# Attention in a two-layer diffusion backbone: order of the score products, and reciprocals of the softmax sums written wide and transposed

## The chip, the cores and the metric

The kernel runs on one NeuronCore of a Trainium2 chip. The metric is device time of one execution in microseconds; the figure for a kernel is the median of its runs. TensorE (PE) does matrix products and transposes, VectorE (DVE) and ScalarE (ACT) work elementwise and along rows, GpSimd (POOL) copies here, SyncE (SP) starts transfers.

## What is computed

Two layers over 256 context and 1024 latent rows of width 1024, all in float32. Each layer has a token mixer (two kinds of attention, gated and merged) and a mixture of experts. The change touches the attention alone:

```python
# windowed, 8 query heads on 2 key heads, sink logit in the softmax
p = sink_softmax(jnp.concatenate([s_loc, s_ctx], axis=-1), sink)   # 3*128 banded + 256 context keys
o = (jnp.einsum('bnkgqs,bnskd->bnqkgd', p[..., :384], vw)
     + jnp.einsum('bnkgqc,bckd->bnqkgd', p[..., 384:], v_c))
# latent (MLA), 8 heads, dense over 256 context + 1024 latent keys
s = jnp.einsum('bqhd,bkhd->bhqk', qn, kn) + jnp.einsum('bqhd,bkd->bhqk', qr, kr)
p = jax.nn.softmax(s * MLA_SCALE, axis=-1)
o = jnp.einsum('bhqk,bkhd->bqhd', p, v)
```

Latent queries see 1280 keys in the latent attention and 640 in the windowed one. Context queries (layer 0 only) see the 256 context keys.

## The kernel before, in words

The attention goes over pairs of 128-row query tiles; a pair has 8 steps n, and one step handles three softmaxes of 128 queries: latent head A, windowed heads W (two heads, one for each key head) and latent head B. A full step (latent queries) and a context step differ in the number of keys. Each layer has 4 pairs of latent tiles, so 32 full steps, and layer 0 has one context pair of 8 steps ahead of them.

Every engine has its own program of the same steps, written out by hand, and waits on counting semaphores.

TensorE (`pair`, with `weave`, which takes one piece of each of two lists by turns) does in step n:

- score products of A for step n+1, three chunks of keys (512, 512 and 256 wide, line 849), woven with the transposes of W's probabilities of step n (groups of 4, 4 and 2 blocks; helper `tr`, line 693)
- transposes of B's probabilities (4, 4, 2), woven with the window's score products of step n+1: `main`, two 512-wide products that each use half the rows of the array (line 827), then `ext`, two 128-wide ones (lines 834, 835)
- `outputs`: probabilities times values, for W (line 900) and for A and B (line 907), each on half the array's columns, then four products that spread the four reciprocals over 64 rows each (line 913): a column of `stat`, read as 64 equal columns, times the identity
- score products of B for step n+1, woven with the transposes of A's probabilities

The first group of B's transposes and the last go to PSUM bank 7, the middle one to bank 6. The last may start only when VectorE has copied the first out, and `outputs` needs ScalarE's copy of the middle one.

VectorE (`pair` in its program) does in step n: `maxima` of A for n+1 (a reduce for each chunk, line 1689, then one over the three results, line 1691, whose semaphore starts ScalarE's exponential, line 1330) with the copy of W's first transposed group in between (line 1700); `divisors` (an addition at line 1537, the reciprocal at line 1735); the copy of B's first transposed group (1700); `masked` for n+1 (lines 1717 and 1721); `results`, which multiplies the outputs by the reciprocals (1537); `maxima` of B for n+1 with the copy of A's first group. ScalarE does the exponentials (1330 latent, 1322 windowed), the copies of the other transposed groups (1340) and the copy of the reciprocal rows (1348). POOL copies the window's keys of a tile to fixed places (lines 2177 to 2183). SyncE loads the queries and the edges of the mask; it waits on the counts of score products and window maxima.

A line such as 693 or 1537 is a helper's, so several uses share it.

Of the kernel before, what the change touches and what calls it, by code (L numbers as in the profile page):

```python
# [14 lines left out]
P = 128  # L15
# [69 lines left out]
def build(nc, a, out):  # L85

    with ExitStack() as ctx:
# [14 lines left out]
        PS = ctx.enter_context(nc.psum_tensor("PS", [P, 8, 512], F32))  # L102

        def at(off, *dims):
            n = int(np.prod(dims))
            assert off + n <= WORDS, (off, dims)
            v = arena[:, off:off + n]
            if len(dims) == 1:
                return v
            names = "abcd"[:len(dims)]  # L110
            return v.rearrange(f"p ({' '.join(names)}) -> p {' '.join(names)}", **{c: d for c, d in zip(names, dims)})


        ident = at(0, P)
# [4 lines left out]
        stat = at(384, 96)  # L119
# [3 lines left out]
        O = R + RING * SLOT  # L123
# [47 lines left out]
        kwm = at(R + 19712, 2, 512)  # L171
        kwz = at(R + 20736, 2, 2, P)
# [2 lines left out]
        qMt = at(O + 19584, 2, MH, P)  # L175
        qWt = at(O + 16768, 2, 4, P)
        mxc = at(480 + 2, 2, 3)

        hTr = at(O, KD, TOK)
        mrgT = at(O + 10240, KD, TOK)  # L180
# [161 lines left out]
        def pd_count(l, lp, n, k):  # L342

            return of(l, lp, 0, 24) + n % 8 * 3 + k

        def last_copy(lp):

            return 6 if lp is not None else 3

        def sM_count(l, lp, n, part, ci):  # L350

            full = lp is not None
            return of(l, lp, 16, 48) + n % 8 * (6 if full else 2) + (part == "B") * (3 if full else 1) + ci + 1
# [9 lines left out]
        def stat_at(n):  # L363

            o = 32 + 24 * (n % 2)
            return dict(negM=o, negW=o + 2, sums=o + 4, es=o + 8, tot=o + 10, rc=o + 12)

        def peeled(eng, n, body):

# [315 lines left out]
        def _(pe):  # L685
# [26 lines left out]
            for l in range(DEPTH):  # L712
                s = L[l]
# [98 lines left out]
                def scores(p, lp, n, part):  # L812


                    u, c, N = n // 4 % 2, n % 4, p * 8 + n
                    full = lp is not None
                    b = score_set(part, n)
                    if part == "W":
                        def main():
                            if full and c == 0:  # L820
                                pe.wait_ge(*s("kw", (lp * 2 + u + 1) * 4))
                            if later(N):
                                pe.wait_ge(*s("pM", 2 * N))
                            for g in range(2):
                                r = slice(g * WD, (g + 1) * WD)
                                if full:
                                    pe.matmul(PS[:, b + 2 * g, :], qWt[r, u, c, :], kwm[r, u, :], start=True, stop=True)  # L827
                                else:
                                    m = pe.matmul(PS[:, b + 2 * g, 0:CTX], qWt[r, u, c, :], kaT[r, 0:CTX], start=True, stop=True)
                            if not full:  # L830
                                m.then_inc(s["sW"], 1)

                        def ext():
                            pe.matmul(PS[:, b + 1, 0:P], qWt[:, u, c, :], kwz[:, u, 0, :], start=True, stop=True)
                            pe.matmul(PS[:, b + 1, 384:512], qWt[:, u, c, :], kwz[:, u, 1, :], start=True, stop=True).then_inc(s["sW"], 1)  # L835
                        return [main, ext] if full else [main]
                    h = 2 * c + (part == "B")
                    nk = TOK if full else CTX

                    def some(i):  # L840
                        if i == 0 and part == "A":
                            if c == 0:
                                pe.wait_ge(*s(f"q_in{u}", (p + n // 8) * 32 + 32))
                            if later(N):
                                pe.wait_ge(*s("mxW", 2 * N))
                        if i == 0 and part == "B":
                            pe.wait_ge(*s("pM", 2 * N + 1))
                        cn = min(512, nk - i * 512)
                        pe.matmul(PS[:, b + i, 0:cn], qMt[0:MQ, u, h, :], kT[0:MQ, h, i * 512:i * 512 + cn], start=True, stop=True).then_inc(s["sM"], 1)  # L849
                    return [lambda i=i: some(i) for i in range((nk + 511) // 512)]  # L850

                def transposes(p, lp, n, part, prev=None):

# [29 lines left out]
                def outputs(p, lp, n):  # L883

                    u, c, N = n // 4, n % 4, p * 8 + n
                    full = lp is not None
                    if full:
                        pe.wait_ge(*s("pt_d", pd_count(l, lp, n, 2)))
                        pe.wait_ge(*s("pt_a", pa_count(l, lp, n, 5)))
                    else:  # L890
                        pe.wait_ge(*s("pt_a", pa_count(l, lp, n, 2)))

                    def half(g):
                        return slice(g * 64, (g + 1) * 64)
                    nw = 5 if full else 2
                    for i in range(nw):
                        for g in range(2):
                            kt = (i, i - 1 if i else 4)[g] if full else i
                            v = va[:, kt, half(g)] if kt < 2 else vw[:, u, kt - 2, half(g)]
                            pe.matmul(PS[half(g), 6, 0:P], v, PT[:, 20 + g * nw + i, :], start=i == 0, stop=i == nw - 1)  # L900
                    pe.wait_ge(*s("pt_a", pa_count(l, lp, n, last_copy(lp))))
                    if full:
                        pe.wait_ge(*s("pt_d", pd_count(l, lp, n, 3)))
                    nm = 10 if full else 2
                    for kt in range(nm):
                        for g in range(2):
                            pe.matmul(PS[half(g), 6, P:2 * P], V[:, kt, half(2 * c + g)], PT[:, place("AB"[g], n, kt), :], start=kt == 0, stop=kt == nm - 1)  # L907
                    pe.wait_ge(*s("rc", N + 1))
                    rc = stat_at(n)["rc"]
                    for j in range(2):  # L910
                        for g in range(2):
                            col = stat[:, rc + 2 * j + g:rc + 2 * j + g + 1].to_broadcast([P, 64])
                            m = pe.matmul(PS[half(g), 6, (2 + j) * P:(3 + j) * P], col, ident, start=True, stop=True)  # L913
                    m.then_inc(s["pv"], 1)

                def weave(xs, ys):
# [159 lines left out]
                if l == 0:  # L1076
                    for t in range(TT):
# [3 lines left out]
                        if t == TC + 3:  # L1081
                            pe.wait_ge(*s("aff", 1))
                            for i in range(TC):
                                m = tr(PS[0:E, 6, 32 + i * P:32 + (i + 1) * P], affc[:, i, :])
# [21 lines left out]
                for i in range(4):  # L1106
                    m = tr(PS[0:32, 7, i * P:(i + 1) * P], affp[:, TC + 2 * i:TC + 2 * i + 2, :])
# [427 lines left out]
        def _(dve):  # L1535
# [12 lines left out]
            for v in range(2):  # L1548
                m = TTR(modT[:, 0, v, 0:2, :].rearrange("p a b -> p (a b)"), PS[:, 7, :].rearrange("p (j r) -> p j r", r=32)[:, :, v], bcol, ALU.add)
# [51 lines left out]
            for l in range(DEPTH):  # L1601
# [74 lines left out]
                def maxima(p, lp, n, part, between):  # L1676

                    st, b, g = stat_at(n), score_set(part, n), "AB".index(part)
                    neg = stat[:, st["negM"] + g:st["negM"] + g + 1]
                    if lp is None:  # L1680
                        dve.wait_ge(*s("sM", sM_count(l, lp, n, part, 0)))
                        between()
                        dve.tensor_reduce(neg, PS[:, b, 0:CTX], AX.X, ALU.max, negate=True).then_inc(s["mxM"], 1)  # L1683
                        return
                    for i in range(3):
                        if i == 1:
                            between()
                        dve.wait_ge(*s("sM", sM_count(l, lp, n, part, i)))
                        dve.tensor_reduce(mxc[:, g, i:i + 1], PS[:, b + i, 0:min(512, TOK - i * 512)], AX.X, ALU.max)  # L1689
                    dve.drain()  # L1690
                    dve.tensor_reduce(neg, mxc[:, g], AX.X, ALU.max, negate=True).then_inc(s["mxM"], 1)
# [35 lines left out]
                def divisors(p, n):  # L1727

                    N, st = p * 8 + n, stat_at(n)
                    dve.wait_ge(*s("tot", N + 1))  # L1730
                    dve.wait_ge(*s("pM", 2 * N + 2))
                    dve.wait_ge(*s("pW", 2 * N + 2))
                    TTR(stat[:, st["sums"]:st["sums"] + 2], stat[:, st["sums"]:st["sums"] + 2], stat[:, st["tot"]:st["tot"] + 2], ALU.add)
                    dve.drain()
                    dve.reciprocal(stat[:, st["rc"]:st["rc"] + 4], stat[:, st["sums"]:st["sums"] + 4]).then_inc(s["rc"], 1)

                def results(p, t0, n):

# [580 lines left out]
```

## Time and profile before

| | us |
|---|---|
| median of 3 runs | 4268.57 (4267.29 to 4273.97) |
| span of the profiled execution | 4263.3 |
| TensorE busy | 4066.0 (95%) |
| VectorE busy | 1886.4 (44%) |
| ScalarE busy | 1060.4 (25%) |

No device time of its own is shown for the profiled execution beside its span; the span counts from its first instruction to its last, and the median of the runs lies 5.3 us above it. In the timeline a row is a group of instructions of one line that follow each other on one engine: start, time from the first's start to the last's end, how many, and in brackets the idle time ahead of it and what ended it. Products overlap their successors, so the step from one row's start to the next row's start tells the cost, not the time in the row. Each float32 product of this kernel is two TensorE instructions, each transpose one.

### The profile page before, as it was taken

What the parts mean: (1) busy time and instruction counts of PE and PEld (TensorE: products, weight loads), DVE (VectorE), ACT (ScalarE), POOL (GpSimd) and SP (SyncE); (2) the same over time, 40 slices, a digit from 0 to 9 for tenths busy, and PEclk for the clock granted to TensorE, in tenths of its full rate; (3) what the DMA queues carried; (4) which work ended last, traced back from release to release, by engine and by line L of the source; (5) the groups of instructions that cost most, each with busy time, mean ns of one, the idle gap of its engine ahead of it and who ended that gap; (6) DMA issues with size and microseconds to landing.
All of it is one profiled execution on the core that took longest, in us unless ns stands there. A gap on an engine that the chain in (4) does not pass through costs nothing.

```text
span 4263.3 us, 78607 instructions
## 1 busy us (share of the span) xinstructions
PE 4066.0 (95%) x31758; PEld 2869.3 (67%) x31758; DVE 1886.4 (44%) x4143; ACT 1060.4 (25%) x2431; POOL 248.7 (6%) x261
## 2 busy tenths in 40 slices
PE   8999999999999799999999999999999987999995
PEld 4555767655544588888886555777644446999995
DVE  2235666532235443333334444666533355444445
ACT  1225555400012111111112323555410120110101
POOL 0000000000000011111111000000000000101012
PEclk9999999999999899999999999999999988999997
DMA  5111000322245798888886221000211437999995
GB/s 206 54 54 46 15 15 16 93 77 88 69 139 192 267 288 268 268 262 263 268 268 188 77 79 39 15 15 15 70 45 44 156 113 232 329 332 326 327 331 174
DMA packets 567868, 652.90 MB, mean 153 GB/s; under 512 B 20260, under 2 KB 495028, under 8 KB 567688
## 3 DMA queue, kind: packets, MB, share of 16 engines
q1 hardware_dynamic: 548744, 605.26, 44.0%
q0 software_dynamic: 18944, 45.11, 4.4%
q8 instruction: 128, 2.10, 0.2%
q14 instruction: 52, 0.43, 0.0%
HBM read 579.46 MB, written 70.86 MB: 153 GB/s over the span
## 4 chain that ended last, share of the span: by engine, by line
PE 84%; DVE 3%; issue 1%; DMA 1%; DVEq 1%; SPq 1%; ACT 0%; POOL 0%; POOLq 0%; ACTq 0%
PE PS L689 34%; PE PS L1173 11%; PE PS L1200 9%; PE PS L693 7%; PE PS L849 7%; PE PS L1019 6%; PE PS L907 3%; PE PS L900 2%; PE PS L827 2%; PE PS L1194 1%; DVE arena L1537 1%; PE PS L913 1%; PE PS L704 1%; SPq L386 1%; DVE arena L1974 1%
## 5 line engine op out<-in xcount | busy, mean ns | idle before, releaser
L689 PE MATMUL PS<-arena 128*128 128x160 f32 (+4 forms) x7200 | 1772.7, 408 | 12.3 <-DVE arena L1537 3.8
L689 PEld LDWEIGHTS PS<-arena 128*128 128x128 f32 x7200 | 1144.2, 191 | 614.9 <-issue 559.7
L1537 DVE TENSOR_TENSOR arena<-arena,PS 128x256 f32<-128x256 f32 (+3 forms) x668 | 293.8, 448 | 1062.7 <-ACT arena L1510 561.8
L1537 DVE TENSOR_TENSOR arena<-arena 128x1024 f32<-128x1024 f32 (+9 forms) x816 | 589.5, 740 | 350.3 <-PE PS L689 234.1
L693 PEld LDWEIGHTS PS<-arena 128*128 128x128 f32 (+1 forms) x3074 | 368.8, 141 | 289.7 <-issue 224.0
L693 PE MATMUL PS<-arena 128*128 128x128 f32 (+1 forms) x3074 | 469.7, 279 | 48.7 <-DVE arena L1537 13.6
L1173 PE MATMUL PS<-arena 128*64 128x128 f32 x8192 | 454.3, 273 | 1.5 <-ACT arena L1496 1.5
L1173 PEld LDWEIGHTS PS<-arena 128*64 128x64 f32 x8192 | 451.8, 137 | 4.5 <-ACT arena L1496 1.9
L1200 PE MATMUL PS<-arena 128*64 128x256 f32 x3584 | 393.8, 380 | 1.2 <-issue 0.7
L1510 ACT ACTIVATE arena<-PS 128x160 f32<-128x160 f32 (+1 forms) x256 | 74.3, 290 | 1198.1 <-PE PS L689 641.6
L849 PE MATMUL PS<-arena 96*128 96x512 f32 (+1 forms) x800 | 356.4, 527 | 4.0 <-issue 2.1
L1200 PEld LDWEIGHTS PS<-arena 128*64 128x64 f32 x3584 | 276.9, 137 | 113.9 <-issue 11.1
L1019 PE MATMUL PS<-arena 128*128 128x512 f32 x576 | 256.6, 599 | 5.3 <-DVE arena L1537 5.2
L1689 DVE TENSOR_REDUCE arena<-PS 128x1 f32<-128x512 f32 (+1 forms) x384 | 230.9, 602 | 65.3 <-PE PS L849 63.9
L1340 ACT ACTIVATE arena<-PS 128x256 f32<-128x256 f32 (+1 forms) x408 | 198.9, 488 | 241.1 <-PE PS L693 229.7
L1537 DVE TENSOR_TENSOR arena<-PS,arena 128x256 f32<-128x256 f32 (+5 forms) x335 | 114.5, 382 | 274.3 <-ACT arena L1348 147.4
L1019 PEld LDWEIGHTS PS<-arena 128*128 128x128 f32 x576 | 107.4, 191 | 135.7 <-issue 131.6
L1330 ACT ACTIVATE arena<-PS,arena 128x1280 f32<-128x1280 f32 (+1 forms) x144 | 177.4, 1232 | 17.5 <-DVE arena L1683 3.8
L1717 DVE CUSTOM_DVE_ANT_0 arena<-PS,arena 128x640 f32<-128x640 f32 (+1 forms) x144 | 111.6, 775 | 110.2 <-PE PS L835 102.0
L907 PE MATMUL PS<-arena 128*64 128x128 f32 x2624 | 157.4, 273 | 0.1
L907 PEld LDWEIGHTS PS<-arena 128*64 128x64 f32 x2624 | 147.5, 137 | 0.4 <-ACT arena L1340 0.4
L849 PEld LDWEIGHTS PS<-arena 96*128 96x128 f32 x800 | 121.0, 191 | 18.3 <-issue 16.0
(203 smaller groups left out, 2253.3 us busy)
## 6 DMA issues: line engine op xcount, KB each, us to landing
arena<-in_w_exp_gate SPq DMA_DIRECT2D x128, 1024.0 KB, 6.6
arena<-in_w_exp_up SPq DMA_DIRECT2D x128, 1024.0 KB, 9.1
arena<-in_w_exp_down SPq DMA_DIRECT2D x128, 1024.0 KB, 8.0
arena<-in_w_ada SPq DMA_DIRECT2D x24, 2048.0 KB, 16.9
arena<-in_w_in SPq DMA_DIRECT2D x32, 512.0 KB, 5.3
h_transposed<-arena SPq DMA_DIRECT2D x20, 512.0 KB, 4.4
x_mid<-arena SPq DMA_DIRECT2D x18, 512.0 KB, 3.1
moe_sum<-arena SPq DMA_DIRECT2D x18, 512.0 KB, 4.3
```

The source lines that it names most:

```text
L689: m = pe.matmul(o, lt, rh, start=start and i == 0, stop=stop and i == n - 1)
L693: return pe.transpose(o, i, ident)
L849: pe.matmul(PS[:, b + i, 0:cn], qMt[0:MQ, u, h, :], kT[0:MQ, h, i * 512:i * 512 + cn], start=True, stop=True).then_inc(s["sM"], 1)
L907: pe.matmul(PS[half(g), 6, P:2 * P], V[:, kt, half(2 * c + g)], PT[:, place("AB"[g], n, kt), :], start=kt == 0, stop=kt == nm - 1)
L1019: m = pe.matmul(PS[:, h, :], (mst1 if isinstance(n, int) and n == 0 else mst)[:, k, :], w_o[:, k, h * 512:(h + 1) * 512], start=k == 0, st ...
L1173: m = pe.matmul(PS[g * 64:(g + 1) * 64, 3 + f % 2, h * N:(h + 1) * N], w[:, k, g * 64:(g + 1) * 64], xgT[:, k, 0:N], start=k == 0, stop=k ...
L1200: m = pe.matmul(PS[g * 64:(g + 1) * 64, b, c0:c0 + 256], lhs(k), rhs(g, k), start=k == 0, stop=k == 3)
L1330: A(PM[:, g, 0:nk], flat(b)[:, 0:nk], ACT.Exp, bias=stat[:, st["negM"] + g:st["negM"] + g + 1], accum_out=stat[:, st["sums"] + 2 + g:st["s ...
L1340: A(PT[:, place(part, n, a0):place(part, n, a1), :].rearrange("p a b -> p (a b)"), PS[:, bank(part, ci), 0:(a1 - a0) * P], ACT.Copy).then_ ...
L1537: return dve.tensor_tensor(o, x, y, op)
L1689: dve.tensor_reduce(mxc[:, g, i:i + 1], PS[:, b + i, 0:min(512, TOK - i * 512)], AX.X, ALU.max)
L1717: dve.tensor_tensor_reduce(out=PW[:, g * nk:(g + 1) * nk], in0=flat(b)[:, c0:c0 + nk], in1=mask[:, u, m0:m0 + nk], scale=WSCALE, scalar=-3 ...
```

## The change

Three things change.

1. The chunks of latent scores are made and reduced in the order 2, 0, 1 instead of 0, 1, 2; chunk 2 is the 256-wide one. Context steps have one chunk.
2. In a full step the two 128-wide window products (`ext`) come ahead of the two 512-wide ones (`main`); the waits that stood ahead of `main` stand ahead of `ext`, and the semaphore for the scores is raised by the last of `main`.
3. The reciprocal on VectorE writes each of its four values 64 times, into a new buffer `rcb` of 128 x 2 x 128, and TensorE transposes the two 128 x 128 halves instead of making four products with the identity.

```diff
+        rcb = at(O + 17792, 2, P)
...
+        def score_chunks(full):
+            return (2, 0, 1) if full else (0,)
...
                     if part == "W":
-                        def main():
+                        def free():
                             if full and c == 0:
                                 pe.wait_ge(*s("kw", (lp * 2 + u + 1) * 4))
                             if later(N):
                                 pe.wait_ge(*s("pM", 2 * N))
+                        def ext():
+                            free()
+                            pe.matmul(PS[:, b + 1, 0:P], qWt[:, u, c, :], kwz[:, u, 0, :], start=True, stop=True)
+                            pe.matmul(PS[:, b + 1, 384:512], qWt[:, u, c, :], kwz[:, u, 1, :], start=True, stop=True)
+                        def main():
+                            if not full:
+                                free()
                             for g in range(2):
...
-                        return [main, ext] if full else [main]
+                            m.then_inc(s["sW"], 1)
+                        return [ext, main] if full else [main]
...
-                    return [lambda i=i: some(i) for i in range((nk + 511) // 512)]
+                    return [lambda i=i: some(i) for i in order]
...
                     pe.wait_ge(*s("rc", N + 1))
-                    rc = stat_at(n)["rc"]
                     for j in range(2):
-                        for g in range(2):
-                            col = stat[:, rc + 2 * j + g:rc + 2 * j + g + 1].to_broadcast([P, 64])
-                            m = pe.matmul(PS[half(g), 6, (2 + j) * P:(3 + j) * P], col, ident, start=True, stop=True)
+                        m = tr(PS[:, 6, (2 + j) * P:(3 + j) * P], rcb[:, j, :])
                     m.then_inc(s["pv"], 1)
...
-                    for i in range(3):
-                        if i == 1:
+                    for nth, i in enumerate(score_chunks(True)):
+                        if nth == 1:
                             between()
-                        dve.wait_ge(*s("sM", sM_count(l, lp, n, part, i)))
+                        dve.wait_ge(*s("sM", sM_count(l, lp, n, part, nth)))
                         dve.tensor_reduce(mxc[:, g, i:i + 1], PS[:, b + i, 0:min(512, TOK - i * 512)], AX.X, ALU.max)
...
-                    dve.reciprocal(stat[:, st["rc"]:st["rc"] + 4], stat[:, st["sums"]:st["sums"] + 4]).then_inc(s["rc"], 1)
+                    dve.reciprocal(rcb.rearrange("p j (g d) -> p (j g) d", g=2), stat[:, st["sums"]:st["sums"] + 4].unsqueeze(2).to_broadcast([P, 4, 64])).then_inc(s["rc"], 1)
```

## Rows read from the trace of the kernel before

**Rows 1.** The page's part 1: busy us, share of the span and instructions

```profile
PE 4066.0 (95%) x31758; PEld 2869.3 (67%) x31758; DVE 1886.4 (44%) x4143; ACT 1060.4 (25%) x2431; POOL 248.7 (6%) x261
```

**Rows 2.** Busy time by stretch: PE, PEld, DVE, ACT, POOL, clock, DMA share, GB/s

```profile
388.20:795.50 407.30, 400.18 (x3464) 285.87 (x3464) 255.18 (x624) 240.03 (x478) 8.87 (x24) 1.00 0.05 14
```

**Rows 3.** Timeline of TensorE from 500 to 536 us

```profile
503.03 2.38 PE L907 MATMUL PS<-arena 128*64 128x128 f32 x40
505.21 0.64 PE L913 MATMUL PS<-arena 128*64 128x128 f32 x8
505.78 1.13 PE L849 MATMUL PS<-arena 96*128 96x512 f32 x2
506.74 0.60 PE L693 MATMUL PS<-arena 128*128 128x128 f32 x4
507.18 1.02 PE L849 MATMUL PS<-arena 96*128 96x512 f32 x2
508.04 0.60 PE L693 MATMUL PS<-arena 128*128 128x128 f32 x4
...
519.02 0.64 PE L913 MATMUL PS<-arena 128*64 128x128 f32 x8
```

**Rows 4.** Timeline of all engines in the same step, 511.9 to 515.8 us

```profile
511.93 1.04 ACT L1340 ACTIVATE arena<-PS 128x512 f32<-128x512 f32 x2 [0.71 <-PE PS L693]
512.17 1.13 PE L693 MATMUL PS<-arena 128*128 128x128 f32 x6
512.37 0.42 DVE L1689 TENSOR_REDUCE arena<-PS 128x1 f32<-128x256 f32 x1 [0.18 <-PE PS L849]
...
513.06 1.33 ACT L1330 ACTIVATE arena<-PS,arena 128x1280 f32<-128x1280 f32 x1
513.23 1.13 PE L827 MATMUL PS<-arena 64*128 64x512 f32 x4
513.24 0.18 DVE L1735 RECIPROCAL arena<-arena 128x4 f32<-128x4 f32 x1
513.34 0.69 DVE L1700 COPY arena<-PS 128x512 f32<-128x512 f32 x1
...
514.29 0.66 PE L693 MATMUL PS<-arena 128*128 128x128 f32 x4
514.79 0.39 PE L834 MATMUL PS<-arena 128*128 128x128 f32 x2
514.99 1.05 ACT L1340 ACTIVATE arena<-PS 128x512 f32<-128x512 f32 x2 [0.51 <-PE PS L693]
...
515.23 0.38 PE L693 MATMUL PS<-arena 128*128 128x128 f32 x2
515.57 0.82 DVE L1717 CUSTOM_DVE_ANT_0 arena<-PS,arena 128x640 f32<-128x640 f32 x1 [1.54 <-PE PS L835]
515.73 1.31 PE L900 MATMUL PS<-arena 128*64 128x128 f32 x20
```

**Rows 5.** VectorE by line and form: count, busy us, mean ns, idle before

```profile
L1689 DVE TENSOR_REDUCE arena<-PS 128x1 f32<-128x512 f32 x256 | 177.0, 691 | 42.8 <-PE PS L849 41.4
L1689 DVE TENSOR_REDUCE arena<-PS 128x1 f32<-128x256 f32 x128 | 54.3, 424 | 22.5 <-PE PS L849 22.5
L1735 DVE RECIPROCAL arena<-arena 128x4 f32<-128x4 f32 x72 | 12.8, 178 | 6.3 <-issue 1.3
L1633 DVE RECIPROCAL arena<-arena 128x2 f32<-128x2 f32 x20 | 3.3, 166 | 182.9 <-ACT arena L1283 182.9
L1911 DVE RECIPROCAL arena<-arena 128x8 f32<-128x8 f32 x2 | 0.4, 202 | 0.1
```

**Rows 6.** Timeline of all engines in a context step, 370 to 374.1 us

```profile
370.03 0.18 DVE L1735 RECIPROCAL arena<-arena 128x4 f32<-128x4 f32 x1
...
371.01 0.42 DVE L1717 CUSTOM_DVE_ANT_0 arena<-PS,arena 128x256 f32<-128x256 f32 x1 [0.81 <-PE PS L829]
...
374.01 0.63 PE L693 MATMUL PS<-arena 128*128 128x128 f32 x4 [0.44 <-DVE arena L1537]
```

More of the change, by code:

```diff
@@ L365, in stat_at @@
             o = 32 + 24 * (n % 2)
-            return dict(negM=o, negW=o + 2, sums=o + 4, es=o + 8, tot=o + 10, rc=o + 12)
+            return dict(negM=o, negW=o + 2, sums=o + 4, es=o + 8, tot=o + 10)
         def peeled(eng, n, body):
@@ L826, in main @@
                                 if full:
-                                    pe.matmul(PS[:, b + 2 * g, :], qWt[r, u, c, :], kwm[r, u, :], start=True, stop=True)
+                                    m = pe.matmul(PS[:, b + 2 * g, :], qWt[r, u, c, :], kwm[r, u, :], start=True, stop=True)
                                 else:
                                     m = pe.matmul(PS[:, b + 2 * g, 0:CTX], qWt[r, u, c, :], kaT[r, 0:CTX], start=True, stop=True)
[L830 to L835, printed above, removed]
-                        return [main, ext] if full else [main]
+                            m.then_inc(s["sW"], 1)
+                        return [ext, main] if full else [main]
                     h = 2 * c + (part == "B")
                     nk = TOK if full else CTX
+                    order = score_chunks(full)
                     def some(i):
-                        if i == 0 and part == "A":
+                        if i == order[0] and part == "A":
                             if c == 0:
@@ L845, in some @@
                                 pe.wait_ge(*s("mxW", 2 * N))
-                        if i == 0 and part == "B":
+                        if i == order[0] and part == "B":
                             pe.wait_ge(*s("pM", 2 * N + 1))
```

## The prediction, made before the changed kernel ran

> **What bounds the kernel now.** I read the page's busy shares first: TensorE is busy 95% of the 4263.3 us span, VectorE 44% [rows 1]. Then the stretch of the full attention steps of layer 0: TensorE is busy 400.18 of 407.30 us, at a granted clock of 1.00, and VectorE 255.18 [rows 2]. So a step lasts as long as TensorE's list of work plus its few waits, and VectorE matters only where its *latency* delays TensorE. Third, the timeline of one step. It repeats every 13.81 us (505.21 to 519.02) [rows 3]. There are 32 full steps a layer, 64 in all (the 512-wide reduce, four a step, stands there x256 [rows 5]), and 8 short context steps. Two waits are in the step. The six transposes from 512.17 take 1.06 us to the next line where six at 0.11 need 0.65: after the last two of W the first group of B waits for ScalarE's copy of W's second group, and 0.10 of the excess goes to the change to half-height products (I take 0.10 for it, between the 0.06 and 0.13 of other such changes, part 1), so the wait is 0.31. And from 515.23 to 515.73 two transposes take 0.50, so the W output products wait 0.18 (0.50 less 0.22 and 0.10) for ScalarE's copy that began at 514.99 and ends after 0.60 [rows 4]. Copy end to product is 0.14.
>
> **Part 1, two transposes for four products.** Each of the four products is two instructions; two half-width ones run beside each other, so 40 take 2.18 us (503.03 to 505.21), 0.055 each, and the eight cost 0.44 [rows 3]. Their last is followed by a change of array shape: 0.57 us instead of 0.44 to the first score product, and that pair takes 0.96 where the next takes 0.86, so 0.67 in all. Afterwards the two transposes cost 0.22, and the change of shape falls ahead of them: 0.13 as now, and 0.06 on the first transposes (four of them behind half-height products take 0.50, 514.29 to 514.79, four behind full ones 0.44, 506.74 to 507.18). 0.41 for 0.67 saves **0.26 us a step** on TensorE [rows 3, 4]. Bounds: 0, if these transposes take more than twice what the others do, and 0.45 if the change of shape costs nothing in its new place.
>
> **Part 2, the reciprocal.** It writes 128x256 instead of 128x4. No row shows a wide one. Narrow ones: 2 elements 166 ns, 4 elements 178, 8 elements 202 [rows 5]: 6.1 ns an element, with no sign of flattening, while a reduce gains 267 ns for 256 more elements, 1.04 ns each [rows 5]. Lower bound 0.42 us (what a 256-wide reduce takes), upper bound, half as much again as the slope, 0.2+248x9.1 ns = 2.5 us. I take the slope, since rows of the same operation are the nearest: 0.202+248x0.0061 = **1.71 us**, 1.53 more than now. Reading four values repeated costs nothing by itself.
>
> **Part 3, chunk order.** The 256-wide chunk goes first, a 512-wide last. TensorE's sum is the same. W's second group is transposed 0.43 us sooner, its copy has 0.71 of idle time ahead of it [rows 4], so the 0.31 wait goes. But the last reduce ahead of the step's maximum is 0.69 us long, not 0.42: all that VectorE and ScalarE do behind it starts 0.27 later, the exponential at 513.33 instead of 513.06. For B the same happens, with no reader near it.
>
> **Part 4, banded products first.** The two 128-wide ones and the 512-wide pair exchange places between the same transposes: TensorE's sum again equal, B's middle group is transposed some 0.6 us sooner. The mask step on VectorE gets its products at about the same distance ahead of the last two transposes, and sits behind the copy of B's first group anyway. The moved wait for the keys meets POOL's copies long done: they follow the previous step's output products at once. SyncE's loads wait on the same counts. I cost this at nothing; its gain is the 0.18 wait, if nothing else comes late.
>
> **The new chain.** Counted against the same 512.17, the start of W's last two transposes. Without waits TensorE reaches B's last two transposes 3.06-0.31-0.06 = 2.69 us later, at 514.86 (the 0.06 behind the half-height pair now falls behind them), and the output products 0.37 later, at 515.23. Those two transposes need bank 7, which VectorE's copy of B's first group frees. VectorE is in order: last reduce 512.37 to 513.06, then 0.45 to the reciprocal as now (513.24 less 512.37 less 0.42) gives 513.51; the copy starts 0.08 before the reciprocal ends (513.34 against 513.42), takes 0.69, and TensorE starts 0.14 later [rows 4]. With a reciprocal of R: 514.26+R. R = 1.71 gives 515.97, a wait of 1.1 us; the output products follow 0.34 later at 516.31, where now they start at 515.73. **+0.58 us**, less the 0.26 of part 1: **+0.32 us a step**. ScalarE's copy for the output is no longer last: the exponential from 513.33 takes 1.33 and 0.08 for its sum, the copy 0.60, and 0.14 to TensorE, 515.48. From there to the next 512.17 nothing else is late: the mask step starts about 515.75, now 515.57, while everything on TensorE is later by more; its next idle time was 1.54 us. Break-even is R = 1.39 us.
>
> It applies to 31 steps a layer, all but the last: 62x0.32 = 19.8 us. In a context step VectorE is on the closed chain (TensorE waits 0.44 for its result product): the reciprocal at 370.03 is followed by 0.81 us idle and the mask step at 371.01 [rows 6]. With R = 1.71 that starts at 371.66, 0.65 later; seven of them make 4.6 us, and TensorE's savings there shorten waits only. The two last steps, and the steps between context and full, I put at +1 us together: the last copy of B moves by 0.65, but in layer 1 the transfers of the next stage are in flight. Sum 25.4. The span was 4263.3; the median of the runs is 5.3 above it, which I leave: 4268.6+25.4 = **4294 us**.
>
> **A rule against the row.** Eight beats an element is another reading of the reciprocal: at 1.04 ns [rows 5] R = 0.15+256x8x1.04 ns = 2.28 us. The Trainium skill, page "VectorE: DVE Perf Modes", section on the fixed hardware budget, says the reciprocal is an iterative divide with a repeat count of 8. By that rule the slope of the narrow rows, 6.1 ns, is too small; the two agree that it isn't one beat.
>
> **Rivals.** (a) *The reciprocal is as fast as any 256-wide operation*, R = 0.42, and the change ends faster. Then the copy is ready for 514.68, ahead of TensorE; the output products start at 515.48, bound by ScalarE's copy behind the later exponential, 0.25 sooner than now. -0.25-0.26 = -0.51, times 62 = -32; context steps hide the rest in their 0.81: 4237 us. For it: short operations are mostly fixed cost. Against it: three widths on one line of 6 ns. It decides below R = 1.39. (b) *Eight beats*, R = 2.28: +0.89 a step, 55, and 7x1.22 = 8.6, and 2: 4334 us. For it the same rows, if the first elements overlap; against it their 6.1. (c) *The change doesn't save on TensorE*: the transposes take as long as the four products, +0.58 a step: 36+4.6+1 = 4310. Against it: 0.11 a transpose everywhere. (d) *The two cancel*: R near 1.39, or more is saved behind the wait than I see: 4268, within 0.2% either way (about what a measurement of this kernel can tell from no change).
>
> **How the numbers follow.** Forecast 0.61, (a) 0.16, (b) 0.10, (c) 0.05, (d) 0.08. Faster is (a), same is (d), slower the rest, 0.76. The forecast's own range, R from 1.6 to 1.85 and 0.05 a step for each joint of the chain, is 4280 to 4306. Down to 4270 it takes half of (d), up to 4340 it takes (c) and (b); left out are (a) and the other half of (d), 2 in 10.
>
> **What would show it.** The reciprocal's row of form 128x256: 1.7 us means forecast, 0.4 rival (a), 2.3 rival (b). The period of the output products: 14.13 us. TensorE idle before the last two transposes of B about 1.1 us, released by the copy at L1700 (its number moves with the diff), and no wait at B's first group. Two instructions where L913 had eight. In a context step the mask step starts 1.6 us behind the reciprocal's start, now 0.98. I am wrong if the wide reciprocal is short, if the wait is there and the period still falls, or if the wait stands elsewhere than behind that copy.

## The result, and the profile after

The changed kernel takes 4293.85 us, median of 4 runs (4292.69 to 4299.52), against 4267.93 for the kernel before, run beside it. The ratio is 1.006, interval 1.0048 to 1.0072: slower, by 20 to 31 us. The profiled execution spans 4291.8 us, 28.5 more than before.

The page's first part: TensorE is busy 27 us less than before and VectorE 89 us more [rows 1], though the whole takes longer.

```profile
PE 4038.6 (94%) x31326; PEld 2849.6 (66%) x31326; DVE 1975.0 (46%) x4143; ACT 1055.1 (25%) x2431; POOL 249.7 (6%) x261
```

VectorE's groups by line and form: the reciprocal of `divisors`, now at line 1743, and the 8-wide one, whose duration hasn't moved [rows 5].

```profile
L1743 DVE RECIPROCAL arena<-arena 128x256 f32<-128x256 f32 x72 | 126.2, 1753 | 6.3 <-issue 1.3
...
L1919 DVE RECIPROCAL arena<-arena 128x8 f32<-128x8 f32 x2 | 0.4, 203 | 0.1
```

A wide reciprocal takes 1.753 us, 6.25 ns for each element beyond 8. Seventy-two of them are 126 us where there were 12.8.

TensorE's idle time grew, then, although its work shrank, and the timeline shows where.

The timeline of all engines in a full step (lines moved with the diff: transposes 698, the two 128-wide window products, called banded below, 832 and 833, the 512-wide pair 841, output products 911 and 918, scores 860, copies of VectorE 1708 and of ScalarE 1348):

```profile
518.78 0.69 DVE L1697 TENSOR_REDUCE arena<-PS 128x1 f32<-128x512 f32 x1 [0.61 <-PE PS L860]
...
519.69 0.60 PE L698 MATMUL PS<-arena 128*128 128x128 f32 x4
519.74 1.33 ACT L1338 ACTIVATE arena<-PS,arena 128x1280 f32<-128x1280 f32 x1 [0.36 <-DVE arena L1699]
519.92 1.75 DVE L1743 RECIPROCAL arena<-arena 128x256 f32<-128x256 f32 x1
520.22 1.13 PE L841 MATMUL PS<-arena 64*128 64x512 f32 x4
...
521.06 0.59 ACT L1348 ACTIVATE arena<-PS 128x512 f32<-128x512 f32 x1
521.59 0.63 DVE L1708 COPY arena<-PS 128x512 f32<-128x512 f32 x1
522.14 0.81 DVE L1725 CUSTOM_DVE_ANT_0 arena<-PS,arena 128x640 f32<-128x640 f32 x1
522.27 0.44 PE L698 MATMUL PS<-arena 128*128 128x128 f32 x2 [0.93 <-DVE arena L1708]
522.64 1.31 PE L911 MATMUL PS<-arena 128*64 128x128 f32 x20
...
523.78 2.35 PE L918 MATMUL PS<-arena 128*64 128x128 f32 x40
...
526.07 0.44 PE L698 MATMUL PS<-arena 128*128 128x128 f32 x2
526.35 0.60 PE L860 MATMUL PS<-arena 96*128 96x256 f32 x2
...
532.64 0.82 PE L698 MATMUL PS<-arena 128*128 128x128 f32 x6
...
533.29 0.39 PE L832 MATMUL PS<-arena 128*128 128x128 f32 x2
...
533.97 1.75 DVE L1743 RECIPROCAL arena<-arena 128x256 f32<-128x256 f32 x1
```

The stretch of the full steps of layer 0, busy time by engine as in [rows 2]: TensorE is now busy in 93% of it, where it was 98%.

```profile
387.50:808.00 420.50, 391.48 (x3316) 281.20 (x3315) 294.44 (x633) 239.29 (x486) 8.91 (x24) 1.00 0.05 14
```

Read the step against [rows 3, 4]. From reciprocal to reciprocal a step lasts 14.05 us (519.92 to 533.97), 0.24 more than before. The wait ahead of B's first group is gone: six transposes take 0.65 us (532.64 to 533.29), six times 0.11. In its place TensorE is idle for 0.93 us ahead of the last two transposes at 522.27, and the bracket names the copy at line 1708, which starts only as the reciprocal ends. ScalarE's copy at 521.06 is done 0.6 us before that and holds nothing up. The two transposes of the reciprocals (526.07) replace eight product instructions: from 525.96, where forty products at 0.055 end, to the scores at 526.35 there are 0.39 us, where the old form cost 0.67.

In a context step VectorE has no idle time left behind the reciprocal, where there had been 0.81 us [rows 6], and TensorE's wait for the result product grew from 0.44 to 0.79:

```profile
364.39 1.75 DVE L1743 RECIPROCAL arena<-arena 128x256 f32<-128x256 f32 x1
...
366.06 0.36 DVE L1725 CUSTOM_DVE_ANT_0 arena<-PS,arena 128x256 f32<-128x256 f32 x1
...
368.95 0.63 PE L698 MATMUL PS<-arena 128*128 128x128 f32 x4 [0.79 <-DVE arena L1545]
...
370.06 1.75 DVE L1743 RECIPROCAL arena<-arena 128x256 f32<-128x256 f32 x1
```

Most such steps last 5.67 us, where they were 5.05.

Where the 28.5 us of the two spans lie, by the first and last reciprocal of `divisors` in each layer: -1.1 ahead of the attention of layer 0, +13.6 in it, +5.3 between the two attentions, +7.7 in that of layer 1, +3.0 behind. So 21.4 us lie in the steps that the change touches. Three of the full steps last 14.40 us instead of 14.05. In each of them VectorE is idle for about 0.4 us without waiting for anything that the profile shows ("issue"), in two of them just ahead of the reciprocal. In the timeline of one of them TensorE's wait grows from 0.93 to 1.28 us:

```profile
505.87 1.75 DVE L1743 RECIPROCAL arena<-arena 128x256 f32<-128x256 f32 x1 [0.43 <-issue]
...
508.23 0.44 PE L698 MATMUL PS<-arena 128*128 128x128 f32 x2 [1.28 <-DVE arena L1708]
```

The kernel before has such pauses too, here in its timeline, and there they cost nothing: from reciprocal to reciprocal a step of 14.17 us is followed by one of 13.46.

```profile
499.78 0.18 DVE L1735 RECIPROCAL arena<-arena 128x4 f32<-128x4 f32 x1 [0.43 <-issue]
```

The stretch between the attentions varies from 1799.4 to 1805.5 us over the ten traces of this study, and the one behind from 1208.1 to 1212.0, with no order by what a kernel does in its attention; the trace of before stands at the low end of both (1799.5 and 1208.1). The other 7 us are therefore not put down to the change.

### The profile page after: what moved, and what is told of

It is laid out like the page before. It is cut to its first block, busy times and chain, and to the rows that moved or that the text cites. A ratio compares the mean times of both kernels' runs of the same rounds, so it can differ in the third digit from the quotient of the medians.

```text
span 4291.8 us, 77743 instructions
## 1 busy us (share of the span) xinstructions
PE 4038.6 (94%) x31326; PEld 2849.6 (66%) x31326; DVE 1975.0 (46%) x4143; ACT 1055.1 (25%) x2431; POOL 249.7 (6%) x261
## 4 chain that ended last, share of the span: by engine, by line
PE 79%; DVE 6%; issue 2%; DMA 1%; DVEq 1%; SPq 1%; ACT 0%; POOL 0%; POOLq 0%; ACTq 0%
PE PS L694 34%; PE PS L1181 10%; PE PS L1208 9%; PE PS L860 6%; PE PS L698 6%; PE PS L1027 5%; PE PS L918 3%; PE PS L911 2%; DVE arena L1743 2%; PE PS L1202 1%; DVE arena L1545 1%; DVE arena L1708 1%; SPq L391 1%; DVE arena L1697 1%; DMA arena<-in_w_exp_down 1%
## 5 line engine op out<-in xcount | busy, mean ns | idle before, releaser
L698 PEld LDWEIGHTS PS<-arena 128*128 128x128 f32 (+2 forms) x3218 | 383.7, 141 | 348.9 <-issue 148.5
L698 PE MATMUL PS<-arena 128*128 128x128 f32 (+2 forms) x3218 | 488.8, 280 | 103.7 <-DVE arena L1708 61.1
L1743 DVE RECIPROCAL arena<-arena 128x256 f32<-128x256 f32 x72 | 126.2, 1753 | 6.3 <-issue 1.3
```

Source lines behind the costliest of these rows:

```text
L698: return pe.transpose(o, i, ident)
L1743: dve.reciprocal(rcb.rearrange("p j (g d) -> p (j g) d", g=2), stat[:, st["sums"]:st["sums"] + 4].unsqueeze(2).to_broadcast([P, 4, 64])).t ...
```

## The experiments

The theory: the reciprocal costs time by the element, and its place in VectorE's queue, ahead of the copy that frees bank 7, turns it into a wait of TensorE. Rival 1: the later maximum that the chunk order brings is what costs. Rival 2: the two transposes are what costs. The step is measured from reciprocal to reciprocal in each trace. Ratios are to the kernel before, run on the same chip.

**A narrow reciprocal, spread by a copy.**

```diff
-                    dve.reciprocal(rcb.rearrange("p j (g d) -> p (j g) d", g=2), stat[:, st["sums"]:st["sums"] + 4].unsqueeze(2).to_broadcast([P, 4, 64])).then_inc(s["rc"], 1)
+                    dve.reciprocal(stat[:, st["sums"]:st["sums"] + 4], stat[:, st["sums"]:st["sums"] + 4])
+                    dve.drain()
+                    dve.tensor_copy(rcb.rearrange("p j (g d) -> p (j g) d", g=2), stat[:, st["sums"]:st["sums"] + 4].unsqueeze(2).to_broadcast([P, 4, 64])).then_inc(s["rc"], 1)
```

> The whole change, but the reciprocal stays 128x4 and a copy on VectorE spreads it over 128x256. Theory (the 1.75 us of the wide reciprocal stand ahead of the copy of B's first group): reciprocal plus copy take about 0.55, the copy of B's first group is ready 0.2 us before TensorE asks, the output products start 3.20 us after W's last two transposes (bound by ScalarE's copy of B's middle group) instead of 4.05, the step falls from 14.05 to about 13.2 us, under the 13.81 of before. Time about 4229 us, ratio to before 0.991. Rival 1 (the later maximum through the chunk order is what costs): the step stays near 14.0, time near 4290. Rival 2 (the transposes cost, not the reciprocal): stays above 4268.

Measured: 4233.17 us, 4 more than expected, ratio 0.9925 (0.9912 to 0.9939). The step is 13.20 us as expected, a context step 5.05. The timeline of all engines:

```profile
508.98 0.18 DVE L1743 RECIPROCAL arena<-arena 128x4 f32<-128x4 f32 x1
509.23 0.29 DVE L1745 COPY arena<-arena 128x256 f32<-128x256 f32 x1
...
509.44 0.68 DVE L1708 COPY arena<-PS 128x512 f32<-128x512 f32 x1
...
510.12 1.07 ACT L1348 ACTIVATE arena<-PS 128x512 f32<-128x512 f32 x2
510.33 0.44 PE L698 MATMUL PS<-arena 128*128 128x128 f32 x2
...
510.85 1.31 PE L911 MATMUL PS<-arena 128*64 128x128 f32 x20
```

No bracket stands at 510.33 any more: VectorE's copy ends at 510.12, before TensorE gets there. What is left is a short wait of the output products at 510.85 for ScalarE's copy: 0.14 behind the end of its first half (510.12 and 0.60), and 0.15 later than the 0.37 in which they follow the transposes otherwise. Both rivals fall: the same orders and the same transposes are here, and the kernel is 0.75% faster than the one before.

**The wide reciprocal behind the copy.**

```diff
-                        divisors(p, n)
                         copy_chunk(p, lp, n, "B")
+                        divisors(p, n)
```

> The whole change with its wide reciprocal, but on VectorE the sums and the reciprocal stand behind the copy of B's first group, not ahead of it. Theory (it is the place in VectorE's queue that costs, not the instruction): full step about 13.2 us as in the narrow case, the mask step starts about where it does in the changed kernel and has room; the context steps keep their 5.67 us since they have no such copy, which leaves 5 us of loss there. Time about 4234, ratio 0.992. Rival 1 (any 1.75 us on VectorE costs, wherever it stands, since the mask step comes later): step 13.8 to 14.05, time 4268 or more.

Measured: 4236.52 us, ratio 0.9934 (0.9921 to 0.9948). Step 13.20 us, context steps still 5.67, both as expected. Timeline of all engines:

```profile
512.15 0.68 DVE L1708 COPY arena<-PS 128x512 f32<-128x512 f32 x1
...
512.97 1.75 DVE L1743 RECIPROCAL arena<-arena 128x256 f32<-128x256 f32 x1
...
513.80 0.44 PE L698 MATMUL PS<-arena 128*128 128x128 f32 x2
514.31 1.31 PE L911 MATMUL PS<-arena 128*64 128x128 f32 x20
514.64 0.76 DVE L1725 CUSTOM_DVE_ANT_0 arena<-PS,arena 128x640 f32<-128x640 f32 x1
```

The same 1.75 us run beside TensorE's transposes and output products and cost a full step nothing. Two lines exchanged turn 0.6% slower into 0.66% faster. In the context steps, which have no such copy, the reciprocal stays on the chain through the mask step and the 0.62 us a step remain.

**The two orders without the reciprocal and the transposes.** The diff's parts 1 and 2 alone.

```diff
+            return (2, 0, 1) if full else (0,)
...
-                        return [main, ext] if full else [main]
+                        return [ext, main] if full else [main]
```

> Both changes of order, with the narrow reciprocal and the four products of before. Theory: both waits of TensorE in the step go, but the output products are then bound by ScalarE's copy behind an exponential that starts 0.27 us later: 3.20 us after W's last two transposes instead of 3.56, step 13.45 us, time about 4246, ratio 0.995. Rival 1 (the orders themselves cost through the later maximum): step 13.81 or more, time 4268 or more.

Measured: 4244.96 us, ratio 0.9955 (0.9941 to 0.9968), step 13.46, as expected. The orders gain; what is left is ScalarE's copy behind its exponential. The timeline of all engines (1341 is the exponential, 1351 the copy):

```profile
510.99 1.33 ACT L1341 ACTIVATE arena<-PS,arena 128x1280 f32<-128x1280 f32 x1 [0.35 <-DVE arena L1702]
...
512.31 1.08 ACT L1351 ACTIVATE arena<-PS 128x512 f32<-128x512 f32 x2
512.53 0.44 PE L698 MATMUL PS<-arena 128*128 128x128 f32 x2
...
513.04 1.31 PE L911 MATMUL PS<-arena 128*64 128x128 f32 x20
```

**The reciprocal and the transposes without the orders.** Part 3 of the diff alone.

```diff
-                            m = pe.matmul(PS[half(g), 6, (2 + j) * P:(3 + j) * P], col, ident, start=True, stop=True)
+                        m = tr(PS[:, 6, (2 + j) * P:(3 + j) * P], rcb[:, j, :])
...
-                    dve.reciprocal(stat[:, st["rc"]:st["rc"] + 4], stat[:, st["sums"]:st["sums"] + 4]).then_inc(s["rc"], 1)
+                    dve.reciprocal(rcb.rearrange("p j (g d) -> p (j g) d", g=2), stat[:, st["sums"]:st["sums"] + 4].unsqueeze(2).to_broadcast([P, 4, 64])).then_inc(s["rc"], 1)
```

> The orders of before, with the wide reciprocal and the two transposes. Theory: the maximum is ready 0.27 us sooner than in the changed kernel, so the chain through the wide reciprocal lets the output products start at 3.78 us instead of 3.56, against 0.28 saved by the transposes: step 13.75 us, minus 4 us over the full steps and plus 5 in the context steps, time about 4269, ratio 1.000. Rival 2 (the transposes save nothing): step 14.03, time about 4286. Rival 1 (only the orders cost): the reciprocal hides and time falls to about 4251.

Measured: 4274.12 us, ratio 1.0019 (1.0010 to 1.0028) where 1.000 was expected. The step is 13.79 us, expected 13.75, context steps 5.67. So the gain in the 62 steps is smaller than expected (0.02 us each), the loss in the context steps is there, and the time lies 5 us above the figure expected. Both rivals (14.03 us a step if the transposes save nothing, 4251 us if only the orders cost) are out. Timeline of all engines:

```profile
516.41 1.75 DVE L1733 RECIPROCAL arena<-arena 128x256 f32<-128x256 f32 x1
...
518.08 0.63 DVE L1698 COPY arena<-PS 128x512 f32<-128x512 f32 x1
...
518.77 0.44 PE L694 MATMUL PS<-arena 128*128 128x128 f32 x2 [0.19 <-DVE arena L1698]
```

With the old orders the same copy is late by 0.19 us only, as TensorE comes there later of itself. In both kernels this copy sets the step, so TensorE's other waits are worth nothing. The changed kernel's step is 0.26 us longer than this one's, which is what its chain starts later, 0.27 us, behind the 512-wide last reduce.

**Each order alone.** The third experiment with one of its two edits undone.

> The kernel before with the chunk order alone. Theory: the wait ahead of B's first group (0.31 us) goes; ScalarE's copy of B's middle group then ends 3.11 us after W's last two transposes, behind the exponential that starts 0.27 later, so the output products start at 3.25 instead of 3.56. Step 13.50 us, time about 4247. Rival 1 (the later maximum costs more than the wait gives): step 13.81 or more.

> The kernel before with the banded products first alone. Theory: the wait ahead of B's first group stays at 0.31, the one ahead of the output products goes: they start at 3.38 us instead of 3.56. Step 13.63 us, time about 4255. The two orders together gave 13.46, so they overlap: 0.31 and 0.18 alone, 0.35 together, since the later exponential binds. Rival 1: no change of the step, since both waits come from the same late ScalarE.

Measured: chunk order alone 4252.0 us, ratio 0.9955 (0.9939 to 0.9972), step 13.50. Banded products first alone 4255.46 us, ratio 0.9967 (0.9955 to 0.9980), step 13.63. The steps are those expected, 0.31 and 0.18 below 13.81, and together 0.35. The two overlap because with both in place the output products wait for ScalarE's copy, whose exponential the chunk order delays (the rows of the third experiment). The first of the two times is 5 us above its figure.

**Less width.** The whole change with 32 or 48 repeats of each value instead of 64. The buffer's other columns are set to one beforehand and stay so: the output rows of those columns are not divided by their sums.

```diff
-                    dve.reciprocal(rcb.rearrange("p j (g d) -> p (j g) d", g=2), stat[:, st["sums"]:st["sums"] + 4].unsqueeze(2).to_broadcast([P, 4, 64])).then_inc(s["rc"], 1)
+                    dve.reciprocal(rcb.rearrange("p j (g d) -> p (j g) d", g=2)[:, :, 0:32], stat[:, st["sums"]:st["sums"] + 4].unsqueeze(2).to_broadcast([P, 4, 32])).then_inc(s["rc"], 1)
```

> The whole change with a reciprocal of half the width: 128x128 elements, 32 repeats of each value; the other half of the buffer holds ones, so the output rows of those columns are not divided by their sums. Theory (6.25 ns an element from 8 to 256): reciprocal 0.95 us, the last two transposes of B ready 2.88 us after W's last two, output products at 3.25; step 13.24 us, below the 13.81 of before, context steps back at 5.05; time about 4230. Rival (the wide reciprocal is slow for its repeated input or for the size as such, not by element): 1.7 us again, 14.05.

> The same with three quarters of the width: 128x192 elements, 48 repeats; the other quarter holds ones and isn't divided. Theory: reciprocal 1.35 us, near the break-even of 1.39 that was forecast, which the handoff measured since (0.05 instead of 0.14 us, copy 0.63 instead of 0.69) moves to 1.52; output products at 3.65 us, step 13.65 us, time about 4259, ratio 0.998. Straight line with e7 and the changed kernel: each 0.1 us of reciprocal above 0.91 us costs 0.1 us a step. Rival: no line, the step jumps where the copy crosses TensorE's request.

Measured, in VectorE's groups by form, for half and for three quarters:

```profile
L1743 DVE RECIPROCAL arena<-arena 128x128 f32<-128x128 f32 x72 | 68.6, 953 | 5.3
```

```profile
L1743 DVE RECIPROCAL arena<-arena 128x192 f32<-128x192 f32 x72 | 97.4, 1353 | 5.3
```

Half: 4235.47 us, ratio 0.9925 (0.9909 to 0.9942), step 13.25, context 5.05. Three quarters: 4265.59 us, ratio 0.9990 (0.9980 to 0.9999), step 13.65, context 5.27. The steps are those expected within 0.01 us, the times 5 and 7 us above their figures. Both rivals, a price for the repeated input or the size as such and a jump in place of a line, are out. With the full width the three points are 0.953, 1.353 and 1.753 us of reciprocal and 13.25, 13.65 and 14.05 us of step: what the instruction grows by, the step grows by. By this line a full step would reach the 13.81 of before at a reciprocal of 1.51 us, and the 13.20 of the first two experiments at 0.90.

## Why the prediction came out as it did

The forecast was 4294 us and the time 4293.85. The direction and the mechanism were right; that the totals agree so closely is luck, as the terms below show.

*The reciprocal's price* was taken from the slope of narrow rows, 6.1 ns an element and 1.71 us; it is 6.25 and 1.753, a straight line from 4 to 256 elements. Rival (a), a short reciprocal, and rival (b), eight beats an element and 2.28 us, are both out. By the rule cited from the Trainium skill, page "VectorE: DVE Perf Modes", section on the fixed hardware budget, taken as eight beats for an element, it would have taken the 2.28 us; the measured 6.25 ns are six beats of 1.04, so this reading of the rule doesn't fit the rows.

*The place of the wait* was right: idle ahead of B's last two transposes, released by VectorE's copy, and none ahead of B's first group. The first two experiments show it from two sides, without the time of the instruction and without its place.

*The size of the wait* was forecast as 1.1 us and is 0.93. The term that was mis-sized is the chain behind the reciprocal. The copy takes 0.63 us, not 0.69, and TensorE starts 0.05 us behind its end, not 0.14, which had been read off a ScalarE copy. That makes the last two transposes start 3.68 us after W's last two (522.27 against 518.59, which is 519.92 less the 1.33 from 532.64 to 533.97), where 3.80 was forecast; the output products follow 0.37 later, not 0.34. A full step costs 0.24 us, not 0.32. The 62 of them cost 14.7 (0.237 each before rounding), not 19.8. Break-even lies at 1.51 us, not 1.39.

*The transposes* save 0.28 us by the rows, forecast 0.26; the step keeps 0.25 of it, as from the output products to W's next last two transposes there are 10.00 us (14.05 less 4.05) where there were 10.25. Rival (c) is out: the step with the narrow reciprocal is 0.26 us below that of the two orders alone (13.20 against 13.46), and differs by these transposes and the spreading copy alone. Rival (d) wanted the two to cancel. At this width they don't; in a full step they would at a reciprocal of 1.51 us, and with the old orders they nearly do (13.79 against 13.81).

*Context steps*: from the first to the last reciprocal of the eight there are 42.57 us, where there were 37.97: 4.6, as forecast, but in part by luck. Five of the seven gaps grew by 0.62 to 0.71, forecast 0.65; the first shrank by 0.08, and the last, whose step already makes scores of a full step, grew by 1.49 (by 0.53 with the two orders alone).

*Joints*, forecast +1 for everything outside those steps. The gap from the last context step to the first full one grew by 1.0 (11.54 us for 10.58), and the last gap of a layer by no more than any other (12.37 for 12.12). Another 1.1 are the three steps of 14.40 us, a term that the forecast didn't have: with the reciprocal and the copy on TensorE's chain, a pause of VectorE isn't made up any more. What causes the pause is open.

The terms measured add up to 21.4 us (14.7, 4.6, 1.0 and 1.1) where 25.4 were forecast; the median moved by 25.9, with 20 to 31 in its interval. Over the nine changed kernels the median moved by 1.7 us less to 4.6 us more than the attention of the trace did, so the 4.5 us between are within the scatter, at its upper end. That they belong to the change wasn't shown, and it is these that bring the sum of the terms back to the forecast.

*What else comes late* in a full step was forecast as nothing, and apart from those pauses nothing did: with the chain relieved, the mask step, exponentials and results fitted into a step of 13.20 us.

## What to carry to other kernels

Price an instruction by its own operation's rows and look at how they grow with width before trusting a neighbour of the same shape: a reciprocal of 256 elements took 1.753 us here, a reduce over as many 0.424 [rows 5]. Widening an idle engine's instruction isn't free when a short copy that frees a buffer is queued behind it; put the copy first, or compute narrow and spread with a copy (0.18 and 0.29 us here), which gave the fastest kernel of those that do the whole computation, 0.9925 of the time before. And the parts of a change don't add up: the orders alone gained 0.35 us a step, but with them in place the wide reciprocal and its transposes cost 0.59 (13.46 to 14.05), where without them they cost nothing (13.81 to 13.79). Removing one engine's waits had left the next chain no slack.

## What the runs showed that I had not expected

TensorE's transposes started 0.05 us behind the end of the VectorE copy that they waited for (522.22 to 522.27), where its products started 0.14 behind ScalarE's copy [rows 4]. The products also change the array's shape, which the transposes don't. Whether the difference lies in the engine, in the kind of wait or in that change is open. And a copy of 512 columns took 0.63 us directly behind the wide reciprocal and 0.66 to 0.69 elsewhere; why was not tried.
